# Experts' tokens and outputs moved through row tables in DRAM in place of selection matmuls, with the last norm by token

### What does this kernel compute?

```python
def rms_norm(x, g):
    xf = x.astype(jnp.float32)
    y = xf * lax.rsqrt(jnp.mean(xf * xf, axis=-1, keepdims=True) + RMS_EPS)
    return (y * g.astype(jnp.float32)).astype(x.dtype)
...
def swiglu(x, wg, wu, wd):
    return (jax.nn.silu(x @ wg) * (x @ wu)) @ wd

def top2_moe_swiglu(x, router_w, router_b, exp_wg, exp_wu, exp_wd):
    B, T, D = x.shape
    xt = x.reshape(B * T, D)
    logits = (xt @ router_w).astype(jnp.float32) + router_b.astype(jnp.float32)
    probs = jax.nn.softmax(logits, axis=-1)
    top_p, top_i = lax.top_k(probs, TOP_K)
    top_p = top_p / jnp.sum(top_p, axis=-1, keepdims=True)
    combine = jnp.sum(jax.nn.one_hot(top_i, N_EXPERTS, dtype=jnp.float32) * top_p[..., None], axis=1).astype(x.dtype)
    out = jnp.zeros_like(xt)
    for e in range(N_EXPERTS):
        out = out + combine[:, e:e + 1] * swiglu(xt, exp_wg[e], exp_wu[e], exp_wd[e])
    return out.reshape(B, T, D)
...
        xp = xp + gt2p * rms_norm(fp, n_ffn_post)
        xs = xs + gt2s * rms_norm(fs, n_ffn_post)
```

### Which lines change?

- GpSimd fills two tables of rows in DRAM with zeros after the first layer's mixing. When the router has chosen, VectorE works out for each token the two rows of the table that it goes to, and GpSimd stores the 256 tokens' rows there with four indirect DMAs.
- A job loads its 128 rows with one plain DMA, one job ahead; TensorE turns them with 8 transposes in the last step but one of the job before. Their rounded part and rest are then split by ScalarE and VectorE. The selection matrices, the gather, the turning of weights, the scatter and the accumulator are gone, and with them the first unit of the next job ahead of the scatter.
- A job's outputs go from PSUM to SBUF (ScalarE) and to the second table by one plain DMA of 512 KB (GpSimd). After the last job four indirect DMAs load each token's two output rows; ScalarE and VectorE weight and add them, take the norm token by token, and TensorE turns the result back with 16 transposes.
- The buffers of the hidden activations are doubled, and the last step's hidden activations are turned one unit earlier. The last two tiles of the modulation move behind the router on TensorE. The router picks from the logits in place of the probabilities, and the two lists for jobs' places and weights are gone.

```diff
-        names = ["LG", "EXL", "PR", "RA", "OH1", "PR2", "OH2", "CH", "WT", "PM"]
+        names = ["LG", "RA", "OH1", "LG2", "OH2", "CH", "ROWS", "OVER"]
         RT = {n: scratch(2, G * NE).rearrange("p (g e) -> p g e", g=G) for n in names}
         R2 = [scratch(2, G) for _ in range(8)]
         CNT = scratch(2, 4 * NE).rearrange("p (n e) -> p n e", n=4)
-        JOBP = scratch(2, G * NJ).rearrange("p (g j) -> p g j", g=G)
-        JOBW = scratch(2, G * NJ).rearrange("p (g j) -> p g j", g=G)
         JOBE = scratch(2, NJ)
-        JT = scratch(2, G * NE).rearrange("p (g e) -> p g e", g=G)
         JOBI = sb("JOBI", NJ + 1, I32)
+        ROWI = sb("ROWI", 2 * G, I32).rearrange("p (g k) -> p g k", g=G)
+        SHARE = sb("SHARE", 2 * G).rearrange("p (g k) -> p g k", g=G)
         WARM = sb("WARM", 2)
-        YNAT = B[1].rearrange("p c t -> p (c t)").rearrange("p (g d) -> p g d", g=G)
-        YSB = B[1].rearrange("p c t -> p (c t)")[:, D:2 * D]
-        ACC = B[2]
+        YNAT = flat[1].rearrange("p (g d) -> p g d", g=G)
+        HN = flat[0].rearrange("p (g d) -> p g d", g=G)
+        XN = flat[1][:, 0:D]
+        YB = W[:, RING * LOAD:RING * LOAD + D]
+        ZERO = sb("ZERO", D // 4)
+        PICK = [flat[n].rearrange("p (k d) -> p k d", k=2) for n in (0, 2)]
+        x_rows = nc.dram_tensor("x_rows", (NJ * SLOTS, D), F32, kind="Internal").ap()
+        y_rows = nc.dram_tensor("y_rows", (NJ * SLOTS, D), F32, kind="Internal").ap()
+        x_jobs = x_rows.rearrange("(j s) d -> j s d", s=SLOTS)
+        y_jobs = y_rows.rearrange("(j s) d -> j s d", s=SLOTS)
...
+            def turn_tokens(j):
+
+                pe.wait_ge(xn_full, 16 * j + 16)
+                for c in range(C):
+                    last = nc.tensor.transpose(PS[6 + c // 4][:, P * (c % 4):P * (c % 4) + P], XN[:, P * c:P * c + P],
+                                               IDENT)
+                last.then_inc(xt_psum, 1)
+
+            def swiglu(phase, base, j, groups):
+                if phase == "exp":
+                    pe.wait_ge(xhi_ready, j + 1)
+                    pe.wait_ge(x_split, j + 1)
                 for s in range(NS):
-                    if phase == "exp" and s == 1:
-                        pe.wait_ge(selT_sbuf, j + 1)
                     for n in range(4):
-                        if phase == "ffn" or s or n:
-                            gate_up(phase, base, j, s, n, groups)
+                        gate_up(phase, base, j, s, n, groups)
                         if n == 1 and s:
                             turn_hidden(base, s - 1, groups)
-                    if s:
-                        down(phase, base, j, s - 1, groups)
-                turn_hidden(base, NS - 1, groups)
-                between()
-                down(phase, base, j, NS - 1, groups)
+                    if phase == "exp" and s == 1:
+                        pe.wait_ge(down_free, j + 1)
+                    for f in range(2):
+                        if s:
+                            down(phase, base, j, s - 1, f, groups)
+                        if s == NS - 1 and f == 0:
+                            turn_hidden(base, s, groups)
+                    if phase == "exp" and s == NS - 2:
+                        turn_tokens(j + 1)
+                for f in range(2):
+                    down(phase, base, j, NS - 1, f, groups)
...
-            modulation(1, 10, MOD_TILES)
...
-            def gather(j):
-
-                pe.wait_ge(sel_ready, j + 1)
-                if not (isinstance(j, int) and j == 0):
-                    pe.wait_ge(scat_acc, 4 * (j - 1) + 1)
-                for banks, part in (((1, 3), HNHI), ((6, 7), HNLO)):
-                    for c in range(C):
-                        for g in range(G):
-                            last = mm(PS[banks[c // 4]][:, P * (c % 4):P * (c % 4) + P], part[:, g, P * c:P * c + P],
-                                      SELR[:, g], start=(g == 0), stop=(g == G - 1))
-                    last.then_inc(gather_psum, 1)
-
-            def turn_weights(j):
-                pe.wait_ge(sel_ready, j + 1)
-                for g in range(G):
-                    last = nc.tensor.transpose(PS[2][:, P * g:P * g + P], SELW[:, g], IDENT)
-                last.then_inc(selT_psum, 1)
-
-            def first_unit(j):
-                pe.wait_ge(xhi_ready, j + 1)
-                pe.wait_ge(x_split, j + 1)
-                gate_up("exp", NS * j + NS, j, 0, 0, 1)
-
-            def job(j):
-                swiglu("exp", NS * j + NS, j, 1, lambda: gather(j + 1))
-                turn_weights(j + 1)
-                first_unit(j + 1)
-                pe.wait_ge(ey_sbuf, j + 1)
-                for b in range(4):
-                    for half in range(2):
-                        c = 2 * b + half
-                        last = mm(PS[(6, 7, 1, 3)[b]][:, TT * half:TT * half + TT], YNAT[:, 0, P * c:P * c + P],
-                                  SELWT, start=True, stop=True)
-                    last.then_inc(scat_psum, 1)
-
+            pe.wait_ge(down_free, 1)
+            modulation(1, 10, MOD_TILES)
             pe.wait_ge(mod_ready, 6)
-            gather(0)
-            turn_weights(0)
-            first_unit(0)
+            turn_tokens(0)
             with pe.Fori(0, NE) as j:
-                job(j)
+                swiglu("exp", NS * j + NS, j, 1)
             over = pe.value_load(JOBI[0:1, NJ:NJ + 1], min_val=0, max_val=NOVER)
             with pe.Fori(0, over) as j:
-                job(j + NE)
-            norm_sum(8)
+                swiglu("exp", NS * (j + NE) + NS, j + NE, 1)
+            turn_outputs(1)
...
+            def tokens_high(j):
+
+                act.wait_ge(xt_psum, j + 1)
                 for b in range(2):
-                    last = fn(XHI[:, 4 * b:4 * b + 4, 0:SLOTS], PS[1 + 2 * b].rearrange("p (c s) -> p c s", c=4),
-                              ACT.Copy)
+                    last = fn(XHI[:, 4 * b:4 * b + 4, 0:SLOTS], PS[6 + b].rearrange("p (c s) -> p c s", c=4), ACT.Copy)
                 last.then_inc(xhi_ready, 1)
 
             def job(j):
                 fn(WARM[:, 1:2], WARM[:, 0:1], ACT.Silu)
-                hidden = swiglu("exp", NS * j + NS, j, 1)
-                hidden(NS - 1)
-                split("exp", 2 * FFN_LOADS, j)
-                gathered(j + 1)
-                split("exp", 2 * FFN_LOADS + 1, j)
+                swiglu("exp", NS * j + NS, j, 1)
+                tokens_high(j + 1)
+                for u in range(AHEAD):
+                    split("exp", 2 * FFN_LOADS + u, j)
                 act.wait_ge(lo_used, 2 * FFN_LOADS * (j + 1) + UNITS["exp"])
+                act.wait_ge(y_free, 16 * j + 32)
                 for half in range(2):
-                    last = fn(YNAT[:, 0, 512 * half:512 * half + 512], PS[4 + half], ACT.Copy)
-                last.then_inc(ey_sbuf, 1)
-
-            gathered(0)
+                    last = fn(YB[:, 512 * half:512 * half + 512], PS[4 + half], ACT.Copy)
+                last.then_inc(down_free, 1)
+
             for u in range(AHEAD):
                 split("exp", u)
+            tokens_high(0)
             with act.Fori(0, NE) as j:
                 job(j)
             act.wait_ge(jobs_ready, 1)
             over = act.value_load(JOBI[0:1, NJ:NJ + 1], min_val=0, max_val=NOVER)
             with act.Fori(0, over) as j:
                 job(j + NE)
-            act.wait_ge(moe_done, 1)
-            norm(8, ACC)
+            for g in range(G):
+                act.wait_ge(pick_full[2 * g], 16)
+                fn(PICK[g][:, 0], PICK[g][:, 0], ACT.Copy, scale=SHARE[:, g, 0:1]).then_inc(pick_act, 1)
+            for g in range(G):
+                act.wait_ge(pick_dve, g + 1)
+                last = fn(PICK[g][:, 1], PICK[g][:, 0], ACT.Square, accum_out=NSUM[:, g, 0:1])
+            last.then_inc(nsum_act, 1)
+            act.wait_ge(nsum_act, 3)
+            fn(NROOT, NSUM[:, :, 0], ACT.Sqrt, scale=1.0 / D, bias=BIASES[:, 0:1]).then_inc(nsum_act, 1)
+            act.wait_ge(nsum_dve, 3)
+            for half in range(2):
+                hs = slice(512 * half, 512 * half + 512)
+                fn(YNAT[:, 0, hs], PICK[0][:, 0, hs], ACT.Copy, scale=NROOT[:, 0:1]).then_inc(yn_act, 1)
...
+            pool.wait_ge(zero_ready, 1)
+            pool.dma_start(x_rows.rearrange("(s j) (h d) -> s (j h) d", s=SLOTS, h=4),
+                           ZERO.unsqueeze(1).to_broadcast([P, 4 * NJ, D // 4])).then_inc(y_free, 16)
+            pool.dma_start(y_rows[NE * SLOTS:].rearrange("(s j) (h d) -> s (j h) d", s=SLOTS, h=4),
+                           ZERO.unsqueeze(1).to_broadcast([P, 4 * (NJ - NE), D // 4])).then_inc(y_free, 16)
...
+            def tokens_in(j):
+                src = x_jobs[j] if isinstance(j, int) else x_jobs[bass.ds(j, 1)].rearrange("a s d -> (a s) d")
+                pool.dma_start(XN, src).then_inc(xn_full, 16)
+
+            def job(j):
+                pool.wait_ge(xt_psum, j + 1)
+                tokens_in(j + 1)
```

(169 more changed lines are left out.)

137 lines of the change are left out of this document (52 added, 85 removed).

### What did one profiled run look like?

The page is one execution under the profiler, slowest core; times in us unless marked ns, Lnnn a source line. Parts: engine busy times, 40 slices in busy tenths (PEclk is TensorE's granted clock), DMA queues, the critical chain, the costliest instruction groups (busy, mean ns, idle before and its releaser), DMA issues.

```text
span 1881.5 us, 32541 instructions
## 1 busy us (share of the span) xinstructions
PE 1750.8 (93%) x11450; PEld 1416.2 (75%) x11450; DVE 1284.2 (68%) x1902; ACT 983.0 (52%) x1354; POOL 132.6 (7%) x208
## 2 busy tenths in 40 slices
PE   4989999987889998999599999999999999999997
PEld 2767777766678886987478787878788787878785
DVE  3445666675265553221499898989898988989897
ACT  1322222321244442332278787878787777778684
POOL 0133333330000000110000000000000000000000
PEclk9999999987989999999799999999999999999998
DMA  9531111021765345324589798979798997979790
GB/s 401 228 146 42 42 42 42 3 92 56 310 222 198 136 179 227 126 95 174 229 314 377 295 367 308 372 299 372 293 379 325 348 365 307 378 284 373 304 340 23
DMA packets 61368, 442.87 MB, mean 235 GB/s; under 512 B 7008, under 2 KB 8160, under 8 KB 10080
## 3 DMA queue, kind: packets, MB, share of 16 engines
q1 hardware_dynamic: 59184, 437.81, 60.3%
q10 hardware_dynamic: 1584, 2.79, 0.4%
q0 software_dynamic: 512, 1.05, 0.2%
HBM read 438.99 MB, written 2.62 MB: 235 GB/s over the span
## 4 chain that ended last, share of the span: by engine, by line
PE 81%; DVE 11%; DMA 3%; issue 2%; ACT 2%; POOL 1%; DVEq 0%; ACTq 0%; POOLq 0%; SPq 0%
PE PS L884 34%; PE PS L913 18%; PE PS L634 4%; PE PS L611 3%; PE PS L963 3%; DMA MIX<-w_mod 3%; PE PS L1058 2%; PE PS L1081 2%; PE PS L968 2%; PE PS L901 1%; DVE MIX L1664 1%; PE PS L717 1%; PE PS L575 1%; DVE LO L1522 1%; PE PS L591 1%
## 5 line engine op out<-in xcount | busy, mean ns | idle before, releaser
L1522 DVE TENSOR_TENSOR LO<-W,HI 128x1024 fp32r<-128x1024 f32 x662 | 782.9, 1222 | 117.7 <-ACT HI L1116 70.6
L1116 ACT ACTIVATE HI<-W 128x1024 fp32r<-128x1024 f32 x662 | 689.5, 1062 | 141.7 <-PE PS L884 72.2
L884 PE MATMUL PS<-HI,XHI 128*128 128x512 f32 x970 | 393.7, 406 | 13.5 <-ACT XHI L1315 11.2
L884 PE MATMUL PS<-HI,XLO 128*128 128x512 f32 x970 | 380.9, 393 | 0.0
L884 PE MATMUL PS<-LO,XHI 128*128 128x512 f32 x970 | 294.7, 392 | 9.0 <-DVE LO L1522 8.5
L884 PEld LDWEIGHTS PS<-LO,XHI 128*128 128x128 f32 x970 | 181.2, 188 | 55.6 <-DVE LO L1522 16.3
L884 PEld LDWEIGHTS PS<-HI,XHI 128*128 128x128 f32 x970 | 183.2, 189 | 52.7 <-issue 12.9
L884 PEld LDWEIGHTS PS<-HI,XLO 128*128 128x128 f32 x970 | 183.7, 189 | 35.0
L913 PE MATMUL PS<-HI,HHI 128*128 128x512 f32 x484 | 188.9, 390 | 1.5 <-ACT HHI L1292 1.5
L913 PE MATMUL PS<-HI,HLO 128*128 128x512 f32 x484 | 188.3, 389 | 0.0
L913 PE MATMUL PS<-LO,HHI 128*128 128x512 f32 x484 | 145.5, 389 | 0.0
(11 more groups left out here) (290 smaller groups left out, 2132.5 us busy)
## 6 DMA issues: line engine op xcount, KB each, us to landing
W<-w_exp SPq DMA_DIRECT2D x298, 1024.0 KB, 5.2
W<-w_ffn SPq DMA_DIRECT2D x33, 1024.0 KB, 4.8
MIX<-w_mod SPq DMA_DIRECT2D x28, 1024.0 KB, 11.3
W<-w_mod SPq DMA_DIRECT2D x20, 1024.0 KB, 11.8
W<-w_rkv SPq DMA_DIRECT2D x8, 1792.0 KB, 7.4
W<-w_qkv SPq DMA_DIRECT2D x8, 1536.0 KB, 8.1
W<-w_o SPq DMA_DIRECT2D x1, 4096.0 KB, 12.0
W<-w_o SPq DMA_DIRECT2D x1, 3072.0 KB, 9.7
```

The lines of the kernel that those rows point to most:

```text
L884: last = mm(PS[2 * (s % 2) + g], x[:, 2 * n + k, T * g:T * g + T], w[:, 512 * k:512 * k + 512], start=(n == 0 and k == 0 and i == 0 and le ...
L1116: fn(HI[:, u % NBUF], raw_unit(phase, u), ACT.Copy).then_inc(hi_ready, 1)
L1522: tt(LO[:, u % NBUF], raw_unit(phase, u), HI[:, u % NBUF].bitcast(F32), ALU.subtract)\
```

### What were the times without the change?

| what | value |
| --- | --- |
| median of 3 runs | 1893.92 us (1893.42 to 1895.1) |
| span of the profiled execution | 1881.5 us |
| TensorE busy | 1750.8 us (93%) |
| VectorE busy | 1284.2 us (68%) |
| ScalarE busy | 983.0 us (52%) |
| GpSimd busy | 132.6 us (7%) |
| DMA, mean over the span | 235 GB/s |
| in 1149:1251, inside the experts' loop | PE busy 100.78 of 102.00 us, DVE 90.27, ACT 78.26, granted clock 1.00, DMA share 0.87 at 339 GB/s |
| highest DMA rate of a slice in 860:950 | 441 GB/s |
| a store of 256 KB (out_x), issue to landing | 2.5 us |

### What did the forecast say?

TensorE was taken to bound the experts' loop, busy 100.78 of 102.00 us. Loop -48, start -3, end +6 and dense layer -1 us gave -46 us: 1848 us, range 1826 to 1868.

### Faster or slower?

Change in run time: -2.5%.

| | before | after |
| --- | --- | --- |
| median | 1893.67 us (1892.68 to 1895.1, 4 runs) | 1846.37 us (1844.72 to 1849.31, 4 runs) |
| ratio to before | | 0.9752, 95% interval 0.9738 to 0.9766 |
| span of the profiled execution | 1881.5 us | 1847.7 us |
| a job, from one gather (after: turning of tokens) to the next | 102.08 us | 96.63 us |
| first unit of the first job starts | 942.95 us | 953.05 us |

Such differences arise ahead of the experts.

A forecast was written before the change was run, and what follows sets the result against it.

The forecast's parts named there:

- The sum of a job: Experts' loop: gather 3.52, scatter 3.47 and about 0.4 us of turned weights go, 8 transposes come; 5.7 us a job, -48 us.
- The transposes of the tokens: Added on TensorE in each job: 8 transposes, 1.5 to 1.8 us by the nearest pairs (0.37 to 0.45 us for two).
- The small stalls stay about as long: At a job's boundary: ScalarE's copy and table load lose the scatter's cover, other changes give some back; length about unchanged.
- VectorE's lighter boundary and the earlier turn: At a job's boundary: VectorE's 4 us less work and the earlier turn give some time back; no separate size.
- The start: Router's end to first unit: indirect stores, load and 8 transposes at 8 + 3 + 3.5 us replace lists, memset, gather; -3 us.
- The dense layer: Dense layer: the earlier turn of its last hidden activations gives -1 us.
- The end: After the last down matmul: store, four indirect loads, weighting, norm and transposes at 28 us against 22.3; +6 us.
- The way to a slower kernel: Boundaries as long as before, slow indirect transfers, 30 us more at both ends: 1925 us; slower by over 0.2% given 0.04.

### Why was the prediction right, and the terms that were off?

The prediction was 1848 us (1826 to 1868); the kernel took 1846.37 us, 0.9752 (0.9738 to 0.9766) of the time before.

**The main cause.** The gather and the scatter by selection matmuls were 3.52 + 3.47 us of TensorE's time in each of nine jobs, and TensorE bounds that loop. A job fell from 102.08 to 96.63 us; from the first unit to the last down matmul the loop fell by 47.1 us (916.2 to 869.0). Idle matmuls of the same 7 us put back into the changed kernel made a job 101.67 us and the kernel 1893.12 us, 1.0018 (0.9997 to 1.0040) of before. That shows it.

**The sum of a job.** The prediction took off the gather, the scatter and 0.4 us of turned weights and added 1.5 to 1.8 us of transposes: 5.7 us a job, 48 in all, with stalls unchanged. Measured are 5.45 us a job and 47.1 in all. The mechanism was right; that the number came so close is in part luck, since two errors cancel:
- The transposes of the tokens were mis-sized. Eight take 0.87 us, 0.11 each. The estimate read the *duration* of a pair of pipelined transposes (0.38 us) as its cost, where the distance to the next instruction (0.22 us a pair in the chain of waits) was the number to take; the same error made 0.4 us of the two turned weights, which are 0.22. That hid 0.6 us of gain.
- "The small stalls stay about as long" holds for the idle time that the profile shows, 1.22 us a job before and 1.32 after, but not for the distances between starts. By the chains of waits 3.52 + 3.47 + 0.22 - 0.87 = 6.34 us of work left TensorE, and a job became 5.45 shorter: 0.9 us were lost. About 0.6 us of them stand around the turn of the last hidden activations, behind which the gather had stood and now the matmuls of a down unit: the turn takes 0.44 us in place of 0.22, and the 18 matmuls behind it 4.39 us in place of 4.08 (12 take 2.72 elsewhere). The rest, about 0.3 us, is the third unit's second part (LO), which now comes late.

**One wait went and another came.** Before, TensorE waited 1.0 us between two jobs for VectorE, which added the scattered outputs and made the next selections before it split the next unit. That wait is gone. But the matmuls ahead of it had also covered ScalarE, which copies the last outputs (1.08 us), loads a table (1.28) and warms it (0.20) before it splits the third unit. Now TensorE waits 0.94 us for that. With the copy of the outputs left out this wait was 0.28 us and a job 0.69 us shorter. The same shows from the other side: of 6.94 us of idle matmuls put back, 1.9 fell into standstills.

**VectorE's lighter boundary and the earlier turn.** VectorE lost 4.1 us of work a job with the accumulator and the selections, and the last step's hidden activations are turned one unit earlier. The prediction let both "give some back" without a number. Each holds something. With 3.4 us of VectorE's work put back a job was 2.4 us longer on average: 1.4 us in the three jobs at full clock, 2.8 to 3.5 in the five in which the granted clock fell behind TensorE's waits. With the last hidden activations turned late a job was 1.15 us longer. Neither makes the gain, but without them the removed matmuls would have brought less. These figures do not add up to 5.45, since each was taken with the others in place: waits that end at the same point hide one another.

**The start.** The forecast was -3 us for the way from the router to the first unit, with four indirect stores at 8, the load at 3 and the transposes at 3.5 us. From the router's end this way fell by 1.7 us (26.6 to 24.9). VectorE's lists for the jobs took 9.8 us less of it (18.1 us up to the first gather before, 8.3 us up to the first store now), and what follows 8.1 us more. The stores took 8.2 us from the first one's beginning to the last one's landing, the load 3.6, the eight transposes 1.96 at half clock. What the forecast did not see lies ahead of that way. The last two modulation tiles moved behind the router. They had kept TensorE at work while VectorE made the router's normed input; without them TensorE stands still there for 4.4 us and then runs the router at half clock: its 32 matmuls took 6.64 us in place of 3.55 (granted 0.50 and 0.97). In a variant of the changed kernel in which the norm's sum just ahead had still run at full clock (3.70 us) it was the same. Counted from the router's first matmul the start became 1.4 us longer (30.3 to 31.7). With the tiles put back the router was 3.0 us faster, but the four stores took 12.9 us, and the kernel 1848.12 us, ratio 0.9794 (0.9762 to 0.9826), in which a few us cannot be told apart.

**The dense layer.** The earlier turn of its last hidden activations was put at -1 us. Its matmuls took 188.6 us from first to last before, 186.7 after, and 188.5 with the turn put back to its late place: -1.9 us.

**The end.** The forecast was +6 us, from 22.3 to 28. It grew by 3.2 us, from 22.4 to 25.6. The four indirect loads were the term: the first was issued 2.9 us after the last matmul and landed 4.6 us later, the last 9.2 us after the first one's issue. ScalarE's and VectorE's weighting ran in part under their landings.

**The whole.** The parts add up to -47.1 - 1.9 + 1.4 + 3.2 = -44.4 us, against a forecast of -46 and medians that differ by 47.3. The 2.9 us between are not told apart from what executions differ by ahead of the router.

**The way to a slower kernel** (boundaries as long as before, and 30 us more at both ends by slow indirect transfers, 1925 us) did not come about: boundaries kept only 0.9 us a job of the removed work, and each indirect transfer landed 3.4 to 5.5 us after its start (8.8 at most, with the modulation tiles put back).

What stays open: 0.4 us a job between the kernel with TensorE's work back (101.67) and before (102.08) was not taken apart, nor what the table load alone costs, nor why the stores were slower with the modulation tiles put back.

### What carries over to other kernels?

- Moving rows by DMA in place of selection matmuls pays where the multiplying engine bounds the loop and the rows can be asked for a whole stage ahead; the transfers need then only land within that stage (here 10.9 us of a job of 96.6). The DMA share rose with it, from 0.87 to 0.96, so the loads of weights may soon bound a still shorter job.
- Work that is taken from the busiest engine was perhaps the cover of another engine's serial duties. List what the other engines do under it, and expect the difference as a new wait; set against it the waits that the change takes away (here 1.0 us for VectorE went and 0.94 us for ScalarE came).
- Work that fills a wait of the multiplying engine can be worth its clock: without the two modulation tiles the engine stood idle for 4.4 us, and the router behind that wait took 3 us longer at half clock.
- Price a pipelined instruction by the distance between starts in a full stretch, not by its duration.

### What did the runs show of the hardware that was not expected?

- Float32 transposes of 128x128 follow one another every 0.11 us at full clock (8 in 0.87 us) and every 0.245 us at half clock (8 in 1.96 us). A float32 matmul of 256 moving columns shows up as two instructions of 0.216 us each (16 matmuls: 32 instructions, 6.91 us).
- An indirect DMA of 128 rows of 4 KB holds GpSimd for 0.93 to 1.03 us (1.99 once, with the modulation tiles put back), and the next follows 0.30 us later. With the loads of weights over, the four loads of the end landed 4.6 us after issue (the first) and 9.2 us after the first issue (the last).
- The load of 512 KB of tokens took 3.6 us ahead of the loop and 10.9 us (median) inside it, where the DMA share is 0.96 to 0.97, and the weights' loads of 1 MB went from 4.9 us before to 7.2; neither held up an engine. The rows' own traffic alone does not do it: with TensorE's work put back the same rows were moved, a job took 101.67 us at a DMA share of 0.92, and the loads took 6.3 us (tokens) and 5.0 (weights). By the fit of the Trainium skill, page "DMA: Bandwidth & Descriptors", section "Anatomy of one DMA — SWDGE (gpsimd) path", 2.0 us and one more for every 436 thousand bytes, 512 KB would take an estimated 3.2 us. The trace agrees nearly where the queues are quiet and is three times longer where they are full.
- The clock granted in the wait for the first tokens was 0.55 on the mean of 921 to 953 (0.50 in 930 to 945 before), and in both kernels the first unit's matmuls of 512 columns followed one another every 0.43 us, where full clock gives 0.23.
- TensorE came out of a wait of 4.4 us at half clock, also where it had gone in at full clock (the router's 32 matmuls: 6.9 us for 3.8). Shorter waits did not always cost the clock. With VectorE's work put back TensorE waited 0.93 to 0.97 and then 1.47 to 1.50 us between jobs; behind that the granted clock fell at four of seven boundaries (mean of the job 0.97 or 0.98) and stayed at 1.00 at three, a difference of 1.5 to 2.1 us a job.
